# First modulation group by column halves, and the first projections by feature tile, in a two-layer diffusion backbone

## The chip, the cores and the metric

The kernel runs on one core of a Trainium2 chip, in float32. The metric is the device time of one execution in microseconds, from the first instruction to the last.

## What is computed

Two layers over 256 context tokens and 256 latent tokens, 1024 features each. Every layer modulates its normed input, runs three token mixers side by side (latent attention, neighbourhood attention, an mLSTM in both directions), merges them, and then runs 16 experts. Only the beginning of layer 0 matters here:

```python
mod = silu(c) @ w_mod[l] + b_mod[l]            # 1024 -> 6 * 1024, for the latent stream
mod_c = silu(c_ctx) @ w_mod[l] + b_mod[l]      # the same for the context stream
sh1, sc1, gt1, sh2, sc2, gt2 = split(mod, 6)
h = rmsnorm(x, g_pre1[l]) * (1.0 + sc1) + sh1
hc = rmsnorm(xc, g_pre1[l]) * (1.0 + scc1) + shc1
(cq, ckv, kr, nq, nk, nv, mq, mk, mv, mo, mg, bg) = split(h @ w_in)
gates = mg + b_ml      # 16 columns: input and forget gates of the mLSTM, two directions, four heads
```

`mq`, `mk`, `mv` are the queries, keys and values of the mLSTM (256, 256 and 512 columns of `w_in`). Its scan needs, per token, running sums of log-sigmoid of the forget gate and running maxima, which come from `mg`.

## The kernel before

The program is written engine by engine, each with its own list of instructions, and semaphores tie them together. So the order on each engine is the order of the code.

**Weights.** SP issues all weight loads in one list (`issue_order`, from `weight_loads`), mostly 1 MB each, into a ring of seven slots (`SLOTS`, `load` at L497). A load into a slot waits until the semaphore `used` has counted the load that was there before; loads are used in the order of the list. In layer 0 the list begins with eight loads of modulation group 0, 128 rows x 2048 columns each (`("mod", 0, 0, k)`, rows of 8 KB), then the block of 256 columns for `mq`, two parts of modulation group 1, the block for `mk`, a part of group 1, and the two blocks for `mv` with three parts of group 1 behind and between (`FIRST_SUMMED`, L112). A block of 256 columns is read as 1024 rows of 1 KB.

**Start of layer 0.** TensorE (L933 to L943) turns the conditioning vectors, makes the modulation products of four of the eight loads (`mod_product`: four matmuls a load, one per strip of 512 columns, each on its own 32 columns of the array and its own 32 partitions of PSUM bank 6), turns the normed x (`first_turn`, 32 transposes, copied out by ScalarE and VectorE), makes the other four, and turns the summed row (`mod_turn`). Between them VectorE adds bias and gain (`mod_row`, L1961 and L1962), and ScalarE copies the turned row to `modT` (`mod_cols`). ScalarE then scales and shifts the context half of each of the eight feature tiles of `hT`, VectorE the latent half (L1643, L2033).

**First projections.** TensorE makes `mq0` as the tiles come (`first_rows_mq0`, L964), then `gate_parts` (L977), `gate_rows`, `mq1`, `mk0`, `mk1` (through `project`, L913), then a small turn of the gate rows (`rows_tr`, L999 to L1004), then `mv` in two halves of four token tiles. `first_mods(step)` waits until VectorE has taken some parts of modulation group 1 and then counts their ring slots as free, which the next projection's first matmul signals.

**VectorE.** After the scaling it sums parts 0 and 1 of group 1 (`mod_part`, L1981 and L1978, two instructions a part), waits for the gate rows that ScalarE has copied, runs the gate chain (L2041 to L2064, ends with `rows_ready`), sums parts 2 to 7, and goes on with the mLSTM's exponents (L2082).

**Banks.** A projection's PSUM bank comes from `_assign_banks`: in turn 0 to 3, bank 7 for `nq`, `nk`, `nv`. `pj_index` numbers the projections, and a projection waits until the last one in its bank has been taken.

Of the kernel before, what the change touches and what calls it, by code (L numbers as in the profile page):

```python
# [118 lines left out]

def weight_loads(layer):  # L120
# [26 lines left out]
def ring_loads(layer):  # L147
# [30 lines left out]
def pj_index(l, name):  # L178

    if l == 0 and name in ("gate_parts", "mq0"):  # L180
        return int(name == "gate_parts")
    return l * len(PROJECTIONS) + PROJECTIONS.index(name)
# [90 lines left out]
def backbone(nc, x, c, ctx, c_ctx, w_mod, b_mod, g_pre1, g_post1, g_pre2, g_post2, w_in, g_q, g_kv, w_uq, w_ukv,  # L273
             rpb, b_ml_gates, g_ml, w_br_mla, w_br_na, w_br_ml, w_out, w_router, w_e1, w_e3, w_e2, rope, out):
    with ExitStack() as stack:
# [61 lines left out]
        gate_sum = view(21008, 2, 2, 32)  # L337
        first_acc = [view(4096, SLOT), view(6144, SLOT)]
# [115 lines left out]
        def _(sp):  # L454
# [49 lines left out]
            for l in range(2):  # L504
                n_ring, n_expert = BASE[l], BASE[l] + len(ring_loads(l))
                for (kind, lw, *a), j in issue_order(l):
# [21 lines left out]
                    if kind == "max":  # L528
                        L, half = layers[l], a[0]
                        if half == 0:  # L530
                            sp.wait_ge(sem("rows_ready"), before("rows_ready", l) + 1)
                            for d in range(2):
# [5 lines left out]
                             maxima[l, 4 * half:4 * half + 4, L.tq].rearrange("(a u) t -> a u t", a=1).to_broadcast([P, 4, nt_]))  # L538
                    elif kind == "mod":
# [274 lines left out]
        def _(pe):  # L814
# [45 lines left out]
            def merge_mods(l, u):  # L860
# [3 lines left out]
                for o, first in SUMMED[l].items():  # L864
                    if u == first + KD:
                        mod_sum(o, mod_acc)
                    if u == first + KD + 2:
                        mod_turn(o)

# [61 lines left out]
            for l, L in enumerate(layers):  # L931
                tq = L.tq
                if l == 0:  # L933
# [23 lines left out]
                def first_rows_mq0(w):  # L957

                    assert pj[0] == pj_index(0, "mq0")
                    pj[0] += 1  # L960
                    for k in range(KD):
                        pe.wait_ge(sem("n1_lat"), k + 1)
                        pe.wait_ge(sem("n1_ctx"), k + 1)
                        mm = pe.matmul(ps[:, PROJECTION_BANK[pj_index(0, "mq0")], :], w[:, k, 0:P], hT[:, k, :],  # L964
                                       start=k == 0, stop=k == KD - 1)
                    mm.then_inc(sem("proj_ready"), 1)
# [32 lines left out]
                pe.wait_ge(sem("rows_ready"), before("rows_ready", l) + 1)  # L999
                for r in range(2):  # L1000
                    for t in range(4):
                        mm = transpose(ps[:, 4, 256 * r + 64 * t:256 * r + 64 * t + 64],
                                       R3[0:64, r, t * P:(t + 1) * P], 64)
                mm.then_inc(sem("rows_tr"), 1)  # L1004
# [1590 lines left out]
```

## Time and profile before

| | |
|---|---|
| median of three runs | 1856.18 us (1854.73 to 1856.95) |
| profiled execution | 1854.27 us, its span 1852.5 us |
| mean granted clock of TensorE | 0.945 |
| TensorE matmul busy | 1628.1 us (88%) |
| VectorE / ScalarE / GpSimd busy | 614.7 / 334.7 / 164.1 us |
| moved by DMA | 528.37 MB, mean 285 GB/s |

A row of the page's last parts or of a timeline names an engine, a line of the kernel, the operation, its output and inputs, and a count. TensorE's float32 matmul shows as two instructions, called passes here. The length of a matmul row holds the pipeline's end as well, so the distance between starts is the better measure. "Idle before" is time in which the engine had nothing, with what ended it.

### The profile page before, as it was taken

The numbers are of one execution on the slowest core, as the hardware profiler recorded it, in microseconds if no ns is written. First come the engines' busy times: TensorE is split into PE (matmuls) and PEld (weight loads), VectorE is DVE, ScalarE is ACT, GpSimd is POOL, SyncE is SP. The second block draws the span as 40 slices with busy tenths as digits, with TensorE's granted clock in tenths as the row PEclk, the third lists the DMA queues.
The fourth block names the chain that finished last, engine by engine and source line by source line (L and its number), as shares of the span: only waits on it lengthen the run. The fifth ranks groups of instructions, "written<-read, shape, count | busy, mean of one in ns | idle before, by whom it ended". The sixth has DMA issues, their size and how long they took to land.

```text
span 1852.5 us, 22237 instructions
## 1 busy us (share of the span) xinstructions
PE 1628.1 (88%) x9303; PEld 907.6 (49%) x9303; DVE 614.7 (33%) x1142; ACT 334.7 (18%) x830; POOL 164.1 (9%) x211
## 2 busy tenths in 40 slices
PE   6999999999999989889788899999998666676766
PEld 2656454677784423324222477778875223232222
DVE  3755345578753213122020424345223111010101
ACT  4123344111132100100001422442020000000001
POOL 5002200344301000000000001100000000000000
PEclk9999999999999999999999999999999878686778
DMA  9525005264686999999999533236877999999996
GB/s 369 195 69 168 1 1 185 99 217 174 240 310 246 358 422 421 421 421 421 421 421 421 199 106 79 75 129 236 294 313 325 420 421 420 421 420 421 421 420 285
DMA packets 132047, 528.37 MB, mean 285 GB/s; under 512 B 9966, under 2 KB 74644, under 8 KB 76396
## 3 DMA queue, kind: packets, MB, share of 16 engines
q1 hardware_dynamic: 129260, 523.64, 71.7%
q0 software_dynamic: 2688, 3.32, 0.9%
q8 instruction: 74, 1.21, 0.3%
q14 instruction: 25, 0.20, 0.0%
HBM read 525.84 MB, written 1.07 MB: 284 GB/s over the span
## 4 chain that ended last, share of the span: by engine, by line
PE 62%; DMA 32%; DVE 3%; ACT 1%; issue 1%; SPq 0%; DVEq 0%; ACTq 0%
DMA ring<-in_w_e_dram 32%; PE ps L913 14%; PE ps L1490 9%; PE ps L1248 6%; PE ps L1325 5%; PE ps L1233 4%; PE ps L1516 4%; PE ps L1292 3%; PE ps L1188 3%; PE ps L825 2%; PE ps L1423 2%; PE ps L1056 2%; PE ps L1150 2%; PE ps L1451 1%; PE ps L1172 1%
## 5 line engine op out<-in xcount | busy, mean ns | idle before, releaser
L1490 PE MATMUL ps<-ring,arena 128*32 128x256 f32 (+1 forms) x2832 | 379.8, 514 | 106.6 <-DMA ring<-in_w_e_dram 103.7
L1490 PEld LDWEIGHTS ps<-ring,arena 128*32 128x32 f32 (+1 forms) x2832 | 122.9, 130 | 341.5 <-DMA ring<-in_w_e_dram 167.0
L1516 PE MATMUL ps<-ring,arena 128*32 128x256 f32 (+1 forms) x1496 | 207.4, 536 | 66.7 <-DMA ring<-in_w_e_dram 65.2
L913 PE MATMUL ps<-arena,ring 128*128 128x512 f32 (+1 forms) x464 | 169.0, 520 | 0.0
L1516 PEld LDWEIGHTS ps<-ring,arena 128*32 128x32 f32 (+1 forms) x1496 | 67.1, 135 | 203.4 <-issue 101.3
L2448 DVE COPY arena<-ps 32x512 f32<-32x512 f32 (+1 forms) x124 | 68.6, 553 | 276.4 <-PE ps L1516 275.1
L1889 ACT ACTIVATE arena<-ps 128x512 f32<-128x512 f32 (+1 forms) x32 | 15.7, 490 | 729.1 <-PE ps L1490 729.1
L2441 DVE TENSOR_TENSOR arena<-arena,ps 128x512 f32<-128x512 f32 (+1 forms) x32 | 17.7, 554 | 376.4 <-PE ps L1490 376.4
L1571 ACT ACTIVATE arena<-ps 128x256 f32<-128x256 f32 (+7 forms) x176 | 84.4, 485 | 248.8 <-PE ps L1248 115.1
L1978 DVE SCALAR_TENSOR_TENSOR arena<-ring,cT,arena 128x2048 f32<-128x2048 f32 x49 | 123.8, 2561 | 12.2 <-DMA ring<-in_w_mod_dram 11.4
L913 PEld LDWEIGHTS ps<-arena,ring 128*128 128x128 f32 x464 | 86.8, 190 | 74.8 <-issue 71.0
L1233 PE MATMUL ps<-arena 128*128 128x512 f32 (+1 forms) x256 | 89.0, 486 | 1.0 <-DVE arena L2211 1.0
L1325 PE MATMUL ps<-ring,arena 128*128 128x256 f32 x384 | 84.1, 380 | 1.2 <-DVE arena L2262 1.2
L913 PE MATMUL ps<-ring,arena 128*128 128x256 f32 x384 | 84.7, 380 | 0.0
L1325 PEld LDWEIGHTS ps<-ring,arena 128*128 128x128 f32 x384 | 72.6, 190 | 13.0 <-DVE arena L2262 2.4
L913 PEld LDWEIGHTS ps<-ring,arena 128*128 128x128 f32 x384 | 72.2, 190 | 9.5
L1616 ACT ACTIVATE arena<-ps 128x256 f32<-128x256 f32 (+3 forms) x84 | 37.9, 459 | 207.7 <-PE ps L913 199.5
L825 PEld LDWEIGHTS ps<-ident,arena 128*128 128x128 f32 (+2 forms) x360 | 45.8, 163 | 58.3 <-issue 40.2
L1188 PE MATMUL ps<-arena,ring 128*128 128x512 f32 (+1 forms) x192 | 70.7, 492 | 0.0
L825 PE MATMUL ps<-ident,arena 128*128 128x128 f32 (+2 forms) x360 | 62.5, 298 | 8.0 <-DVE arena L2201 3.9
L1292 PE MATMUL ps<-arena,ring 128*128 128x256 f32 x288 | 65.2, 379 | 0.0
L1233 PEld LDWEIGHTS ps<-arena 128*128 128x128 f32 x256 | 48.4, 190 | 27.5 <-issue 23.4
(256 smaller groups left out, 1677.0 us busy)
## 6 DMA issues: line engine op xcount, KB each, us to landing
ring<-in_w_e_dram SPq DMA_DIRECT2D x362, 1024.0 KB, 15.4
ring<-in_w_in_dram SPq DMA_DIRECT2D x44, 1024.0 KB, 9.8
ring<-in_w_mod_dram SPq DMA_DIRECT2D x40, 1024.0 KB, 8.4
arena<-in_w_e_dram SPq DMA_DIRECT2D x17, 1024.0 KB, 7.8
ring<-in_w_out_dram SPq DMA_DIRECT2D x8, 1024.0 KB, 11.0
arena<-in_w_mod_dram SPq DMA_DIRECT2D x8, 1024.0 KB, 13.4
arena<-in_w_br_ml_dram SPq DMA_DIRECT2D x8, 512.0 KB, 6.8
ring<-maxima SPq DMA_DIRECT2D x2, 1024.0 KB, 6.1
```

Source lines behind the costliest of these rows:

```text
L825: return pe.transpose(o, i, ident[0:n, 0:n])
L913: mm = pe.matmul(o(ps[:, PROJECTION_BANK[i], :]), a, b, start=k == 0, stop=k == len(pairs) - 1)
L1188: mm = pe.matmul(ps[:, PROJECTION_BANK[g], tq], gate_w[0][:, k, (f % 2) * P:(f % 2 + 1) * P], hT[:, k, tq], start=k == 0, stop=k == KD - 1 ...
L1233: mm = pe.matmul(ps[:, branch_bank(l, u), tq], wb[:, k0 + k, cols], src[:, k, tq], start=k == 0, stop=k == nk_ - 1)
L1248: mm = pe.matmul(o, wt[:, k, :], at[:, k, :], start=start and k == 0, stop=k == 3, skip_group_check=True)
L1292: mm = pe.matmul(ps[:, (u + half) % 3, tq], blk(wg)[:, k, half * P:(half + 1) * P], hT[:, k, tq], start=k == 0, stop=k == KD - 1)
L1325: mm = pe.matmul(ps[:, o % 6, 0:BLK], merged[:, k, t * P:(t + 1) * P], wo[nb][:, k, :], start=k == 0, stop=k == KD - 1)
L1490: mm = pe.matmul(ps[M * j:M * j + M, m, 0:NW], XSTs[l][e // GROUP % 2][:, kk, e % GROUP, 0:M], w[:, k, j * NW:(j + 1) * NW], start=kk == 0 ...
L1516: mm = pe.matmul(ps[M * j:M * j + M, 3, 0:NW], lhs, w[:, k, j * NW:(j + 1) * NW], start=kk == 0, stop=kk == KD - 1)
L1571: return act.activation(o, i, ACT.Copy)
L1978: ins = dve.scalar_tensor_tensor(out=acc[s], in0=w_slot(n), scalar=cT[:, k, s:s + 1], in1=acc[s], op0=ALU.mult, op1=ALU.add)
L2448: ins = dve.tensor_copy(Yg[ee * CAP:(ee + 1) * CAP, si, at:at + NW], ps[j * CAP:(j + 1) * CAP, 3, 0:NW])
```

## The change

The first modulation group is no longer loaded by rows but by columns. Two halves `q` hold 256 of each strip's 512 columns; a load `("modcols", q, j)` has all 1024 rows of strip `j` (1 MB in rows of 1 KB). Half 0 holds what the feature tiles 0, 1, 4, 5 need, half 1 the tiles 2, 3, 6, 7 (`HALVES`). `first_mod(q, j)` makes the eight matmuls of a load, all on the same 32 columns of the array. Row, turn, copy and scaling are done once per half. Half 0 lies wholly ahead of `first_turn`; the strips of half 1 lie among the projections.

The blocks for `mq` and `mk` leave the ring: they are loaded between the halves into `first_mq` (part of the arena) and `held`. `first_projections` goes feature tile by feature tile and makes `mq0`, `mq1`, `mk0`, `mk1` side by side in banks 0 to 3. Gate parts (bank 4) and gate rows (bank 7) come behind these four. The turn of the gate rows moves between the two halves of `mv`; `first_mods(0)` and `first_mods(1)` now follow each other directly behind the gate rows. As the first six projections have banks of their own, the turn of banks starts anew behind them. ScalarE's list follows the new order. Layer 1 is as before but for its banks.

```diff
+HALVES = ((0, 1, 4, 5), (2, 3, 6, 7))
+FIRST_FEATURES = HALVES[0] + HALVES[1]
...
-    loads = [("mod", *MOD_GROUPS[0], k) for k in range(KD)] if layer == 0 else []
+    loads = [("modcols", q, j) for q in range(2) for j in range(4)] if layer == 0 else []
...
-        loads.append(("in", layer, c, BLK))
+        if layer or c not in (C_MQ, C_MK):
+            loads.append(("in", layer, c, BLK))
...
+FIRST_PROJECTIONS = ["mq0", "mq1", "mk0", "mk1", "gate_parts", "gate_rows"]
...
-    for name in 2 * PROJECTIONS:
-        if name[:2] in ("nq", "nk", "nv"):
+    for i, name in enumerate(FIRST_PROJECTIONS + (2 * PROJECTIONS)[len(FIRST_PROJECTIONS):]):
+        if i < len(FIRST_PROJECTIONS):
+            b = (0, 1, 2, 3, 4, 7)[i]
+        elif name[:2] in ("nq", "nk", "nv"):
...
+                    elif kind == "modcols":
+                        q, strip = lw, a[0]
+                        if q == 1 and strip == 0:
+                            for w, col in ((first_mq, C_MQ), (held, C_MK)):
+                                sp.dma_start(w[:, :].rearrange("p (k n) -> p k n", k=KD),
+                                             w_in[0, :, col:col + BLK].rearrange("(k p) n -> p k n", p=P)).then_inc(sem(f"first_landed_{col}"), 16)
+                        at = MOD_GROUPS[0][1] * SLOT + 512 * strip + 256 * q
+                        load(n, w_slot(n).rearrange("p (k n) -> p k n", k=KD),
+                             w_mod[0, :, at:at + 256].rearrange("(k p) n -> p k n", p=P))
...
-            def mod_product(o, k):
-
-                w = next_slot()
-                for j in range(4):
-                    mm = pe.matmul(ps[32 * j:32 * j + 32, 6, :], cT[:, k, :], w[:, 512 * j:512 * j + 512],
-                                   start=k == 0, stop=k == KD - 1, skip_group_check=True)
+            def first_mod(q, j):
+
+                w = next_slot().rearrange("p (k n) -> p k n", k=KD)
+                for k in range(KD):
+                    mm = pe.matmul(ps[32 * j:32 * j + 32, 5 + q, 0:256], cT[:, k, :], w[:, k, :], start=k == 0, stop=k == KD - 1,
+                                   skip_group_check=True)
                 mm.then_inc(used, 1)
...
-                    for k in range(KD // 2):
-                        mod_product(0, k)
+                    for j in range(4):
+                        first_mod(0, j)
                     first_turn()
-                    for k in range(KD // 2, KD):
-                        mod_product(0, k)
-                    mod_turn(0)
+                    first_mod_turn(0)
...
+                def first_projections():
+
+                    names = FIRST_PROJECTIONS[:4]
+                    for i, k in enumerate(FIRST_FEATURES):
+                        pe.wait_ge(sem("n1_lat"), i + 1)
+                        pe.wait_ge(sem("n1_ctx"), i + 1)
+                        first_rows(k, names[:2])
+                        if i == 3:
+                            first_mod_turn(1)
+                        first_rows(k, names[2:])
+                        if i in (0, 1, 2):
+                            for j in ((0,), (1, 2), (3,))[i]:
+                                first_mod(1, j)
...
-                w = blk(next_slot())
                 if l == 0:
-                    first_rows_mq0(w)
+                    first_projections()
                     parts_of("gate_parts", lambda k: mgw[:, k, :])
...
                 project(l, "gate_rows", lambda b: b[:, :], [(gate_sum.rearrange("p f d h -> p (f d h)"), gate_parts)])
-                feature_major(l, "mq1", w, 1, tq, True)
                 if l == 0:
                     first_mods(0)
-                w = blk(next_slot())
-                for j in range(2):
-                    feature_major(l, f"mk{j}", w, j, slice(0, T), j == 1)
+                else:
+                    feature_major(l, "mq1", w, 1, tq, True)
+                    w = blk(next_slot())
+                    for j in range(2):
+                        feature_major(l, f"mk{j}", w, j, slice(0, T), j == 1)
                 if l == 0:
                     first_mods(1)
...
                     for t in range(4):
                         token_major(l, f"mv{half}{t}", w, t, t == 3)
+                    if l == 0 and half == 0:
+                        rows_turn()
                     if l == 0:
                         first_mods(2 + half)
...
+            def first_mod_row(q):
+
+                cols = slice(256 * q, 256 * q + 256)
+                dve.wait_ge(used, 4 * q + 4)
...
-                    mod_row(0)
-                    dve.wait_ge(sem("mod_col"), 1)
                     dve.wait_ge(sem("raw_lat"), KD)
-                    for k in range(KD):
-                        v = hT[:, k, CTX:T]
...
+                    for q in range(2):
+                        first_mod_row(q)
+                        dve.wait_ge(sem(FIRST_DONE[q] + "mod_col"), 1)
+                        for k in HALVES[q]:
+                            v = hT[:, k, CTX:T]
```

## Rows read from the trace of the kernel before

**Rows 1.** The page's part 4: the chain that ended last, by engine.

```profile
PE 62%; DMA 32%; DVE 3%; ACT 1%; issue 1%; SPq 0%; DVEq 0%; ACTq 0%
```

**Rows 2.** TensorE's timeline, 11 to 75 us: start, length, what, count, idle before.

```profile
11.23 1.94 PE L836 MATMUL ps<-ring,cT 128*32 128x512 f32 x8 [1.08 <-DMA ring<-in_w_mod_dram]
13.73 1.88 PE L836 MATMUL ps<-ring,cT 128*32 128x512 f32 x8 [0.57 <-DMA ring<-in_w_mod_dram]
16.84 1.06 PE L836 MATMUL ps<-ring,cT 128*32 128x512 f32 x8 [1.23 <-DMA ring<-in_w_mod_dram]
...
21.64 6.06 PE L825 MATMUL ps<-ident,arena 128*128 128x128 f32 x32
27.64 3.64 PE L836 MATMUL ps<-ring,cT 128*32 128x512 f32 x32
...
34.54 7.10 PE L964 MATMUL ps<-arena,ring 128*128 128x512 f32 x16 [1.01 <-DVE arena L2033]
41.58 1.92 PE L977 MATMUL ps<-arena,mgw 128*32 128x512 f32 x16
44.22 1.12 PE L913 MATMUL ps<-arena 128*128 128x512 f32 x2 [0.72 <-ACT arena L1616]
45.18 20.76 PE L913 MATMUL ps<-arena,ring 128*128 128x512 f32 x48
65.88 0.71 PE L825 MATMUL ps<-ident,arena 64*128 64x64 f32 x8
66.51 8.69 PE L913 MATMUL ps<-ring,arena 128*128 128x256 f32 x39
```

**Rows 3.** Stretches: length, busy PE, PEld, DVE, ACT, POOL; clock, DMA share, GB/s.

```profile
18.00:20.00 2.00, 0.22 (x4) 0.20 (x8) 0.75 (x1) 0.50 (x2) 2.00 (x5) 0.71 1.02 426
24.00:26.00 2.00, 2.00 (x12) 1.73 (x11) 0.92 (x3) 0.80 (x3) 0.00 (x0) 0.58 1.00 406
26.00:28.00 2.00, 1.96 (x16) 1.27 (x19) 1.53 (x4) 1.41 (x4) 0.13 (x1) 1.00 1.00 418
54.50:57.00 2.50, 2.50 (x7) 1.14 (x6) 2.45 (x7) 0.00 (x0) 0.00 (x0) 1.00 1.00 327
```

**Rows 4.** Timeline of TensorE, 188 us: passes on single 32-column groups.

```profile
188.40 0.59 PE L1099 MATMUL ps<-arena,sum 128*32 128x512 f32 x1
188.41 0.59 PE L1101 MATMUL ps<-arena,sum_turned 128*32 128x256 f32 x2
188.83 0.59 PE L1099 MATMUL ps<-arena,sum 128*32 128x512 f32 x1
```

**Rows 5.** Timeline of ScalarE (one row) and VectorE.

```profile
33.57 0.20 ACT L1571 ACTIVATE modT<-ps 128x32 f32<-128x32 f32 x1 [5.45 <-PE ps L825]
...
31.34 0.69 DVE L1961 TENSOR_TENSOR rows<-ps,rows 128x512 f32<-128x512 f32 x1 [3.18 <-PE ps L836]
32.07 0.75 DVE L1962 SCALAR_TENSOR_TENSOR rows<-rows,one_add 128x512 f32<-128x512 f32 x1
...
56.98 0.41 DVE L2064 TENSOR_SCALAR arena<-arena 32x512 f32<-32x512 f32 x1
57.43 18.76 DVE L1978 SCALAR_TENSOR_TENSOR arena<-ring,cT,arena 128x2048 f32<-128x2048 f32 x8
86.05 9.33 DVE L1978 SCALAR_TENSOR_TENSOR arena<-ring,cT,arena 128x2048 f32<-128x2048 f32 x4 [9.85 <-DMA ring<-in_w_mod_dram]
95.29 3.91 DVE L2082 SCALAR_TENSOR_TENSOR arena<-ring,arena,mixer_consts 128x512 f32<-128x512 f32 x8
```

**Rows 6.** Waits of TensorE, 95 to 575 us: in total, times, longest.

```profile
PE ps L825 <- DVE arena L2201: 3.2, 3, 1.3
...
PE ps L1378 <- ACT arena L1571: 0.2, 1, 0.2
```

**Rows 7.** Waits of SP's queue, whole span: in total, times, longest.

```profile
SPq L502 <- PE ps L1490: 546.9, 237, 18.7
```

**Rows 8.** SP's timeline: two transfers of w_mod.

```profile
81.05 0.81 SPq L502 DMA_DIRECT2D ring<-in_w_mod_dram  x2
```

More of the change, by code:

```diff
@@ L178, in pj_index @@
 def pj_index(l, name):
[L180 to L181 removed]
+    if l == 0 and name in FIRST_PROJECTIONS:
+        return FIRST_PROJECTIONS.index(name)
     return l * len(PROJECTIONS) + PROJECTIONS.index(name)
@@ L337, in backbone @@
         gate_sum = view(21008, 2, 2, 32)
+        first_mq = view(16400, SLOT)
         first_acc = [view(4096, SLOT), view(6144, SLOT)]
@@ L868, in merge_mods, with first_mod_turn @@
                         mod_turn(o)
+            def first_mod_turn(q):
+                pe.wait_ge(sem(FIRST_DONE[q] + "mod_row"), 1)
+                if q:
+                    pe.wait_ge(sem("first_mod_col"), 1)
+                for i in range(2):
+                    b = 2 * q + i
+                    mm = transpose(ps[:, 7, 128 * i:128 * i + 128], mod_tmp[:, 128 * b:128 * b + 128], P)
+                mm.then_inc(sem(FIRST_DONE[q] + "mod_tr"), 1)
             def mod_turn(o):
@@ L955, in _, with first_rows @@
                 pe.wait_ge(sem("wgp_ready"), before("wgp_ready", l) + 1)
-                def first_rows_mq0(w):
-                    assert pj[0] == pj_index(0, "mq0")
-                    pj[0] += 1
-                    for k in range(KD):
[L962 to L966, printed above, removed]
+                def first_rows(k, names):
+                    for name in names:
+                        w, col = (first_mq, C_MQ) if name[:2] == "mq" else (held, C_MK)
+                        pe.wait_ge(sem(f"first_landed_{col}"), 16)
+                        j = int(name[2])
+                        mm = pe.matmul(ps[:, PROJECTION_BANK[pj_index(0, name)], :], w[:, :].rearrange("p (k n) -> p k n", k=KD)[:, k, j * P:(j + 1) * P],
+                                       hT[:, k, :], start=k == FIRST_FEATURES[0], stop=k == FIRST_FEATURES[-1], skip_group_check=True)
+                        if k == FIRST_FEATURES[-1]:
+                            assert pj[0] == pj_index(0, name)
+                            pj[0] += 1
+                            mm.then_inc(sem("proj_ready"), 1)
+                def first_projections():
[10 more added lines that the diff above has]
+                                first_mod(1, j)
                 def parts_of(name, stationary):
@@ L1649, in _ @@
                 if l == 0:
-                    took_plain(mq[:, 0, tq], bank(l, "mq0")[:, tq])
+                    for c2 in range(2):
+                        took_plain(mq[:, c2, tq], bank(l, f"mq{c2}")[:, tq])
+                    for c2 in range(2):
+                        took_plain(mk[:, c2, :], bank(l, f"mk{c2}"), scale=0.125)
                     took_plain(gate_parts, bank(l, "gate_parts"))
@@ L1667, in _, with rows_turned_taken @@
                 act.activation(rA[64:128, :], rA[64:128, :], ACT.Ln, bias=1.0).then_inc(sem("log1p"), 1)
[L1669 to L1675 removed]
+                if l:
+                    took_plain(mq[:, 1, tq], bank(l, "mq1")[:, tq])
+                    for c2 in range(2):
+                        took_plain(mk[:, c2, :], bank(l, f"mk{c2}"), scale=0.125)
+                def rows_turned_taken():
+                    act.wait_ge(sem("rows_tr"), before("rows_tr", l) + 1)
+                    copy(gcol, ps[:, 4, 0:256].rearrange("p (t r) -> p t r", t=4))
+                    act.activation(enm, ps[:, 4, 256:512].rearrange("p (t r) -> p t r", t=4), ACT.Exp, scale=-1.0)\
+                        .then_inc(sem("cols_ready"), 1)
+                if l:
+                    rows_turned_taken()
                 for half in range(2):
@@ L1679, in _ @@
                                    bank(l, f"mv{half}{t}")[:, 0:256].rearrange("p (h v) -> p h v", h=2))
+                    if l == 0 and half == 0:
+                        rows_turned_taken()
                 for u in range(len(L.pairs)):
@@ L1950, in own @@
                 dve.wait_ge(sem("dve_own"), done[0])
+            def first_mod_row(q):
+                cols = slice(256 * q, 256 * q + 256)
+                dve.wait_ge(used, 4 * q + 4)
+                dve.wait_ge(sem("mod_rows_ready"), 1)
+                own(dve.tensor_tensor(mod_tmp[:, cols], ps[:, 5 + q, 0:256], b_row[:, cols], ALU.add))
+                dve.scalar_tensor_tensor(out=mod_tmp[:, cols], in0=mod_tmp[:, cols], scalar=one_add[:, 0:1], in1=g_row[:, cols],
+                                         op0=ALU.add, op1=ALU.mult).then_inc(sem(FIRST_DONE[q] + "mod_row"), 1)
             def mod_row(o):
```

51 lines of the change are left out of this document (23 added, 28 removed).

## The prediction

> **What bounds the kernel now.** I read the page first: the chain that ended last is 62% TensorE and 32% transfers [rows 1]. The transfer part lies in the expert stages, far behind the change. So the question is how much later, or earlier, the head of the program lets TensorE reach the rest. The timeline of TensorE gives the head [rows 2]: the modulation products (L836), the turning of x (L825 x32), the second half of the products, the first query projection (L964), the gate parts (L977), the gate rows (L913 x2), three more query and key projections, a small turn of the gate rows, and from 66.51 us the values (L913, 128x256). The next view [rows 3] has clock and transfer rate by stretch. In [rows 4] one sees what a product on 32 columns costs, in [rows 5] the VectorE and ScalarE steps that TensorE waits for. From 66.51 us to 575 us TensorE hardly waits: behind 95 us its idle time is 10.1 us in 13 rows, the first and last of which stand in [rows 6]. A shift at 66.51 us therefore goes through to the end, unless a later stage swallows it.
>
> **Order of work in the changed head.** TensorE: four strips of the first half, turn of x, half turn of the modulation, then per feature tile four matmuls (two query, two key), with one, two and one strips of the second half behind tiles 1, 2, 3; the second half turn inside tile 4; then gate parts, gate rows, a wait for the third partial product of group 1, values.
>
> **Products of a strip.** Before, four matmuls on the four 32-column groups ride together: 32 instructions in 3.64 us [rows 2], so 0.91 us per 1 MB of weights. After, the eight matmuls of a strip all use one column group, one after the other. In [rows 4] two passes of one matmul on one group (L1099, 512 columns) start at 188.40 and 188.83 us, 0.43 us apart, while another group (L1101) runs beside them. So a pass of 256 columns takes about 0.215 us, a strip 16 x 0.215 = 3.44 us, all eight strips 27.5 us against 7.3 us before. The lower bound is the old 0.91 us per MB, if the passes overlapped after all; the upper is 6.9 us at the lower clock. I take 3.44, since [rows 4] is the same form. The Trainium skill (TensorEngine Tiling (Array Packing), Key Properties) says that different tiles of the array work in parallel, and that changing the tiling mode drains the engine. By the first half of that rule only the neighbours at a strip's edge overlap, some 0.4 us each, which would take 2 to 3 us off.
>
> **Change of form.** A strip between full-width matmuls changes the form twice, six times in all. The one such change of before: 16 passes x 0.43 from 34.54 give 41.42, and L977 starts at 41.58 [rows 2], 0.16 us more. Six are 1.0 us.
>
> **First half.** The first product of before began at 11.23 us, when its megabyte had landed. The new strips are read in pieces of 1 KB a row. For such loads (54.5 to 57 us) the rate was 327 GB/s, against 418 with 8 KB rows [rows 3]: 3.2 against 2.5 us a megabyte. The skill (DMA: Bandwidth & Descriptors, Specifications) has pieces of 512 B and more at line rate; the trace does not agree here, and by that rule the first strip would land at 11.2 us. By the trace the first strip lands at about 11.8 us, and later ones every 3.2 us, just ahead of TensorE. The clock is low at first: the first two products took 1.94 and 1.88 us, the third 1.06 [rows 2], so at about half the rate. I take the lower level up to 15.6 us, as before: 3.8 us hold 4.4 of the eight matmuls, the rest take 1.5 us. First strip done at 17.2, then three at 3.44: 27.5 us. Before, the turn of x started at 21.64.
>
> **Turn of x.** 6.06 us before, with a clock of 0.58 between 24 and 26 us [rows 2, 3]. After, TensorE has no gap ahead of it, so the clock should be up: I take 5.0 us (not under half of the old value, not over it). That gives 32.5 us.
>
> **From there to the first feature.** Before, the last product ended at 31.28, the first feature started at 34.54: 3.3 us, made of two VectorE steps of 0.69 and 0.75, four transposes, ScalarE's copy at 33.57 and the first scaling [rows 2, 5]. Half as wide it is 0.7 less, two transposes less is 0.3 less, but now the last copies out of the turn lie ahead of it, 0.5 more: 2.8 us. First feature at 35.3 us, against 34.54. The second half's row and turn are done by VectorE and ScalarE beside tile 4's matmuls, so I cost only 0.4 us of transposes; the scaled tile 5 is there in time by 1 us. If that cover is gone it is at most 1.5 us.
>
> **Features.** 8 x 4 matmuls x 2 passes x 0.43 = 27.5 us; strips of the second half 13.8; turn 0.4; changes of form 1.0. Last key matmul at 35.3 + 42.7 = 78.0 us. Their weights come ahead of the second half's strips in the queue (landed at about 25 and 28 us), outside the ring, and cost nothing.
>
> **The gate chain.** This decides. Before, it hung on one projection: L964 ended at 41.64, the gate rows' last VectorE step (L2064) at 57.39, 15.75 us later [rows 2, 5]. After, gate parts are made behind all four projections, with the same steps: 78.0 + 15.75 = 93.8 us. Before, TensorE covered this chain with the 20.76 us of matmuls from 45.18. After, nothing is left to cover it, and there is a wait more: TensorE waits ahead of the values for the third partial product of group 1, which VectorE makes only behind the gate rows. Eight such instructions took 18.76 us [rows 5], two are 4.7. Values start at 98.5 us against 66.51: **32.0 us later**, TensorE idle for 17 us. Queued behind that wait are the values and the release of three ring slots, hence the loads of parts 5 to 7, too: before, the transfers of the last two parts were issued at 81.05 [rows 8], 14.5 us behind the start of the values, and VectorE took them up at 86.05. After, they are issued when the second half of the values starts, again 14 to 17 us behind, so VectorE ends its parts 17 us after that, and its next work (L2082, at 95.29 before) comes some 31 us behind the start of the values, about when TensorE is done with them. I add nothing for it, at most 1 us. SP's queue stands meanwhile, as it did.
>
> **Behind it.** The turn of the gate rows (0.71 us, at 65.88 [rows 2]) now lies among the values: 0.7. And TensorE comes from 17 us of idleness. After the idle time at the start, up to 11.23 us, the lower level held for about 4.4 us, and after the idle time at 18 to 20 us (0.71, later 0.58 in [rows 3]) for about 5.8 us: half of each is lost, 2.2 and 2.9. I take 2.6; the ends are 0 and 3.4. The Trainium skill (TensorE: Matmul & The Clock Gate, What's actually happening) has the low clock as the default that activity lifts; the trace agrees.
>
> **Sum.** 32.0 + 0.7 + 2.6 = 35.3 us. The profiled execution took 1854.27 us, so 1889.6; the median of the runs shown is 1.9 us above it: **1891 us**. The new rotation of PSUM banks moves each projection's bank by two; with 10.1 us of idle time in all there, I give it 1 us either way.
>
> **Rivals.**
> A. The clock stays low through the first half, as one narrow product at a time is little work. For: the clock was at 0.58 between 24 and 26 us, with TensorE busy since 21.64 at least [rows 3]. Against: it rose by 16.84 after two short bursts [rows 2]. Price: three strips at 6.9 instead of 3.44, 1.9 on the first, 1 on the turn: +13 us, 1904.
> B. Products of one group overlap, so that a strip costs 1.7 us or less, and the change does more of what it says. The first half then ends with its transfers at about 22 us, five earlier, the second is 7 to 10 shorter: -12 to -15 us, 1877. Against: [rows 4].
> C. Not slower: the delay is swallowed by the expert stages, where transfers bound 32% of the chain [rows 1]. If their stream ran from its own pace, a head that is 35 us late would cost nothing: 1856. It decides from the point where SP has issued expert weights 35 us ahead of need. Against: SP itself waits for TensorE to free slots, 546.9 us on L1490 alone [rows 7], so the stream starts as late as TensorE does. Taking all idle time between 95 and 575 us out (10.1) would not bring it back either.
> D. The gate chain does not decide, since the wait for the third part is met early. It can't be under the order of the code: VectorE does that part behind the gate rows. Without it values would start 4.7 us earlier, 1886; that is within my own range.
>
> **Numbers.** Forecast as worked out, 1883 to 1897: 0.72. A, in full or in part: 0.13. B: 0.10. C: 0.02. Something else that moves the later stages: 0.03. The range leaves out most of B, the far end of A, and C: 1878 to 1903. 0.2% of this time, 3.7 us, is about what a measurement can tell from no change. All cases but C are slower than that: slower 0.97, within 0.02, faster 0.01.
>
> **What would show it.** Right: a strip's 16 passes take 3.4 to 3.5 us; first feature near 35 us; gate rows near 81 us; L2064 near 94; TensorE idle about 17 us in one piece, ended by L1978; values from about 98; everything behind shifted by the same 35 us. Wrong: passes on one group nearer than 0.2 us; clock under 1.00 between 16 and 32 us; a shift at the first expert product or at the end that differs from the one at the values by more than 3 us.

## The result and the profile after

The changed kernel takes 1888.83 us (median, 1887.38 to 1890.20) against 1856.57 us (four runs of the kernel before, one more than above), a ratio of 1.0172 (95% interval 1.0158 to 1.0185): 32.3 us slower. The prediction was 1891 us, 1878 to 1903. The profiled execution took 1889.69 us, its span is 1887.9 us. The first row is the page's busy time of each engine, the second its chain that ended last by engine; the shares of that chain are those of [rows 1] within one point.

```profile
PE 1651.5 (87%) x9367; PEld 919.0 (49%) x9367; DVE 615.3 (33%) x1144; ACT 335.2 (18%) x831; POOL 165.7 (9%) x211
...
PE 63%; DMA 31%; DVE 4%; ACT 2%; issue 1%; SPq 0%; DVEq 0%; ACTq 0%
```

TensorE is busy 23 us longer than before, VectorE hardly longer (615.3 against 614.7). The head, in TensorE's timeline of the changed kernel (start, length, what, count, idle before), answers to [rows 2]. L855 are the strips, L844 the turns, L990 the query and key matmuls, L1020 the gate parts, L942 gate rows and values, L1089 the mLSTM's scores.

```profile
11.81 13.67 PE L855 MATMUL ps<-ring,cT 128*32 128x256 f32 x64 [1.71 <-DMA ring<-in_w_mod_dram]
25.42 4.67 PE L844 MATMUL ps<-ident,arena 128*128 128x128 f32 x32
...
33.20 1.95 PE L990 MATMUL ps<-arena 128*128 128x512 f32 x4 [1.17 <-DVE arena L2104]
...
36.80 3.64 PE L855 MATMUL ps<-ring,cT 128*32 128x256 f32 x16
...
44.00 6.26 PE L855 MATMUL ps<-ring,cT 128*32 128x256 f32 x32
...
53.82 3.64 PE L855 MATMUL ps<-ring,cT 128*32 128x256 f32 x16
...
73.17 1.88 PE L990 MATMUL ps<-arena,held 128*128 128x512 f32 x4
74.98 1.92 PE L1020 MATMUL ps<-arena,mgw 128*32 128x512 f32 x16
77.62 1.13 PE L942 MATMUL ps<-arena 128*128 128x512 f32 x2 [0.72 <-ACT arena L1667]
95.65 16.28 PE L942 MATMUL ps<-ring,arena 128*128 128x256 f32 x64 [16.90 <-DVE arena L2048]
111.86 0.71 PE L844 MATMUL ps<-ident,arena 64*128 64x64 f32 x8
...
127.14 1.99 PE L1089 MATMUL ps<-arena 64*128 64x512 f32 x8 [0.57 <-ACT arena L1667]
```

One gap stands out. The first feature starts at 33.20 us, 1.3 us sooner than before. The narrow strips of the second half stand between the features and take 3.6, 6.3 and 3.6 us. The last key matmul ends at 75.05, the gate rows at 78.75, and then TensorE idles for 16.90 us, ended by VectorE at L2048, the partial products of group 1. VectorE, in its own timeline, answers to [rows 5].

```profile
63.73 4.61 DVE L2048 SCALAR_TENSOR_TENSOR arena<-ring,cT,arena 128x2048 f32<-128x2048 f32 x2
81.63 0.69 DVE L2112 SCALAR_TENSOR_TENSOR arena<-arena 64x512 f32<-64x512 f32 x1 [13.29 <-ACT arena L1717]
...
90.38 0.41 DVE L2135 TENSOR_SCALAR arena<-arena 32x512 f32<-32x512 f32 x1
90.82 18.77 DVE L2048 SCALAR_TENSOR_TENSOR arena<-ring,cT,arena 128x2048 f32<-128x2048 f32 x8
118.17 9.33 DVE L2048 SCALAR_TENSOR_TENSOR arena<-ring,cT,arena 128x2048 f32<-128x2048 f32 x4 [8.59 <-DMA ring<-in_w_mod_dram]
127.42 3.91 DVE L2153 SCALAR_TENSOR_TENSOR arena<-ring,arena,mixer_consts 128x512 f32<-128x512 f32 x8
```

From 68.34 to 81.63 us VectorE itself has nothing to do: parts 0 and 1 are done, and the gate rows aren't there. The gate chain ends at 90.79, part 2 at about 95.5, and TensorE starts at 95.65. Clock and transfer rate by stretch (columns as in [rows 3]):

```profile
12.00:14.00 2.00, 2.00 (x6) 0.79 (x5) 0.18 (x1) 1.94 (x5) 0.57 (x1) 1.00 1.10 346
16.00:18.00 2.00, 2.00 (x15) 1.08 (x12) 0.85 (x2) 1.91 (x7) 0.80 (x2) 1.00 1.11 276
20.00:22.00 2.00, 2.00 (x12) 1.07 (x12) 0.00 (x0) 0.00 (x0) 1.88 (x6) 1.00 1.11 347
84.00:88.00 4.00, 0.00 (x0) 0.00 (x0) 3.86 (x5) 0.00 (x0) 0.00 (x0) 0.50 0.00 0
96.00:100.00 4.00, 4.00 (x10) 3.15 (x10) 4.00 (x2) 0.00 (x0) 0.00 (x0) 0.50 0.55 154
```

The clock fell to 0.50 while TensorE idled, and stayed there for the first 4.5 us of values. In the first row the clock column reads 1.00, yet only six passes ran in 2 us, where 12 ran between 20 and 22 us: they start 0.43 us apart, twice the later step, up to about 15 us. I go by the passes there. Transfers in rows of 1 KB ran at 346 GB/s.

**Where the time went.** Values start 29.1 us late (95.65 against 66.51). The scores start at 127.14 against 94.97 before, 32.2 us late: 0.7 for the turn that moved in between, 2.3 for the clock. Behind that nothing is added or taken in the mixers of layer 0: the output projection's first matmul is 32.1 us late, its last one, in layer 1, 33.4 (L1325 before, L1376 after; the line's first and last start stand in the row). The two profiled spans differ by 35.4 us. What comes on top of 32.2 lies behind the first of these, at the expert stages and later, and single executions differ by as much there: the kernel of experiment 5, whose values start when those of the kernel before do, has a span of 1857.8 us against 1852.5. The medians differ by 32.3.

```profile
L1325 PE MATMUL ps<-ring,arena x384: 379/379/483, 491.8 to 1380.3; 128*128 128x256 f32 x192
```

```profile
L1376 PE MATMUL ps<-ring,arena x384: 379/379/483, 523.9 to 1413.7; 128*128 128x256 f32 x192
```

### The profile page after: what moved, and what is told of

It is laid out like the page before. It is cut to its first block, busy times and chain, and to the rows that moved or that the text cites. A ratio compares the mean times of both kernels' runs of the same rounds, so it can differ in the third digit from the quotient of the medians.

```text
span 1887.9 us, 22367 instructions
## 1 busy us (share of the span) xinstructions
PE 1651.5 (87%) x9367; PEld 919.0 (49%) x9367; DVE 615.3 (33%) x1144; ACT 335.2 (18%) x831; POOL 165.7 (9%) x211
## 3 DMA queue, kind: packets, MB, share of 16 engines
q8 instruction: 74, 1.21, 0.3%
## 4 chain that ended last, share of the span: by engine, by line
PE 63%; DMA 31%; DVE 4%; ACT 2%; issue 1%; SPq 0%; DVEq 0%; ACTq 0%
DMA ring<-in_w_e_dram 31%; PE ps L942 13%; PE ps L1541 8%; PE ps L1299 6%; PE ps L1376 4%; PE ps L1284 4%; PE ps L1567 4%; PE ps L1343 3%; PE ps L1239 3%; PE ps L844 2%; PE ps L1474 2%; PE ps L1107 2%; PE ps L1502 2%; PE ps L990 1%; PE ps L1201 1%; PE ps L855 1%
## 5 line engine op out<-in xcount | busy, mean ns | idle before, releaser
L1541 PE MATMUL ps<-ring,arena 128*32 128x256 f32 (+1 forms) x2832 | 378.7, 512 | 101.5 <-DMA ring<-in_w_e_dram 98.4
L1541 PEld LDWEIGHTS ps<-ring,arena 128*32 128x32 f32 (+1 forms) x2832 | 122.5, 130 | 337.1 <-DMA ring<-in_w_e_dram 165.3
L942 PE MATMUL ps<-arena,ring 128*128 128x512 f32 (+1 forms) x416 | 148.3, 512 | 0.0
L2048 DVE SCALAR_TENSOR_TENSOR arena<-ring,cT,arena 128x2048 f32<-128x2048 f32 x49 | 123.8, 2561 | 9.4 <-DMA ring<-in_w_mod_dram 8.6
L942 PEld LDWEIGHTS ps<-arena,ring 128*128 128x128 f32 x416 | 77.7, 190 | 64.1 <-issue 60.3
L942 PE MATMUL ps<-ring,arena 128*128 128x256 f32 x384 | 87.2, 387 | 16.9 <-DVE arena L2048 16.9
L942 PEld LDWEIGHTS ps<-ring,arena 128*128 128x128 f32 x384 | 73.7, 194 | 27.8 <-issue 17.7
L1376 PE MATMUL ps<-ring,arena 128*128 128x256 f32 x384 | 84.1, 380 | 1.2 <-DVE arena L2333 1.2
L1376 PEld LDWEIGHTS ps<-ring,arena 128*128 128x128 f32 x384 | 72.6, 190 | 13.0 <-DVE arena L2333 2.4
L844 PEld LDWEIGHTS ps<-ident,arena 128*128 128x128 f32 (+2 forms) x360 | 44.1, 159 | 57.4 <-issue 39.0
L1239 PE MATMUL ps<-arena,ring 128*128 128x512 f32 (+1 forms) x192 | 70.7, 492 | 0.0
L844 PE MATMUL ps<-ident,arena 128*128 128x128 f32 (+2 forms) x360 | 60.8, 291 | 8.3 <-DVE arena L2272 3.9
L1284 PEld LDWEIGHTS ps<-arena 128*128 128x128 f32 x256 | 48.4, 190 | 27.5 <-issue 23.4
## 6 DMA issues: line engine op xcount, KB each, us to landing
arena<-in_w_mod_dram SPq DMA_DIRECT2D x8, 1024.0 KB, 13.7
```

Of the source, the lines that this page charges most:

```text
L844: return pe.transpose(o, i, ident[0:n, 0:n])
L942: mm = pe.matmul(o(ps[:, PROJECTION_BANK[i], :]), a, b, start=k == 0, stop=k == len(pairs) - 1)
L1239: mm = pe.matmul(ps[:, PROJECTION_BANK[g], tq], gate_w[0][:, k, (f % 2) * P:(f % 2 + 1) * P], hT[:, k, tq], start=k == 0, stop=k == KD - 1 ...
L1284: mm = pe.matmul(ps[:, branch_bank(l, u), tq], wb[:, k0 + k, cols], src[:, k, tq], start=k == 0, stop=k == nk_ - 1)
L1376: mm = pe.matmul(ps[:, o % 6, 0:BLK], merged[:, k, t * P:(t + 1) * P], wo[nb][:, k, :], start=k == 0, stop=k == KD - 1)
L1541: mm = pe.matmul(ps[M * j:M * j + M, m, 0:NW], XSTs[l][e // GROUP % 2][:, kk, e % GROUP, 0:M], w[:, k, j * NW:(j + 1) * NW], start=kk == 0 ...
```

## The experiments

Each ratio is taken from all runs of both kernels, with the kernel before measured in the same round, and is not quite the quotient of the medians. The median of the kernel before was 1857.31 us for experiments 1, 2, 3 and 5, 1857.36 for 4 and 6, and 1857.89 for 7 and 8.

**1. VectorE's spare time used for the parts.** The 16.9 us of idleness have two candidates: the late gate chain, and the wait for part 2, which the code puts behind it.

```diff
-                    for k in FIRST_SUMMED[0]:
+                    for k in range(4):
                         mod_part(1, k)
...
-                    for k in range(FIRST_SUMMED[0][-1] + 1, KD):
+                    for k in range(4, KD):
                         mod_part(1, k)
```

> The changed kernel, but VectorE sums parts 0 to 3 of modulation group 1 ahead of the gate chain (it idles there for 13.3 us), not parts 0 and 1 only. Theory (the wait for part 2 behind the gate chain leaves TensorE idle for 16.9 us, and the lower clock behind it costs 2.3): TensorE goes from the gate rows at 78.75 us straight to the values, clock 1.00 there, the mLSTM scores (L1089 in the changed kernel, 127.1 us) come at 107.7, and the whole ends 19 us before the changed kernel, near 1869.5 us. Rival (the late gate chain itself binds, the part only adds its own 4.7 us): 1884 us, with TensorE still idle until the chain ends at 90.8.

Measured: 1870.75 us, ratio to the kernel before 1.0078 (1.0063 to 1.0093), where the changed kernel has 1.0172. TensorE's timeline of this kernel:

```profile
33.27 3.62 PE L990 MATMUL ps<-arena 128*128 128x512 f32 x4 [1.17 <-DVE arena L2104]
...
79.38 1.13 PE L942 MATMUL ps<-arena 128*128 128x512 f32 x2 [0.72 <-ACT arena L1667]
80.34 13.98 PE L942 MATMUL ps<-ring,arena 128*128 128x256 f32 x64
...
109.53 1.99 PE L1089 MATMUL ps<-arena 64*128 64x512 f32 x8 [0.56 <-ACT arena L1667]
...
120.79 2.50 PE L1107 MATMUL ps<-arena 128*128 128x129 f32 x20 [1.37 <-DVE arena L2171]
```

The values follow the gate rows without a gap, though the gate chain is as late as it was. So it is the wait for the part that cost the 16.9 us, and the clock behind it; the chain's lateness is hidden under the values (it ends at 92.55 us here, and the turn that needs it starts at 94.25). The scores come 1.8 us later than I expected, since in this execution the clock was at 0.50 under the first features (stretch of 33.4 to 36.8 us, next row). Behind the scores, the last row above shows a wait that the changed kernel doesn't have, 1.37 us for VectorE. The total is 1.3 us above the theory's and far from the rival's 1884.

```profile
33.40:36.80 3.40, 3.40 (x5) 1.34 (x6) 0.70 (x2) 1.08 (x3) 0.29 (x1) 0.50 1.09 345
```

**2. Strips of the second half together.** `first_mods_together` takes all its slots first, and then goes through the feature tiles with one matmul on each column group.

```diff
-                        if i in (0, 1, 2):
-                            for j in ((0,), (1, 2), (3,))[i]:
-                                first_mod(1, j)
+                        if i == 2:
+                            first_mods_together(1, range(4))
...
+            def first_mods_together(q, js):
+
+                ws = [next_slot().rearrange("p (k n) -> p k n", k=KD) for j in js]
+                for k in range(KD):
+                    for j, w in zip(js, ws):
+                        mm = pe.matmul(ps[32 * j:32 * j + 32, 5 + q, 0:256], cT[:, k, :], w[:, k, :], start=k == 0, stop=k == KD - 1,
+                                       skip_group_check=True)
+                        if k == KD - 1:
+                            mm.then_inc(used, 1)
```

> The changed kernel, but the four strips of the second half are multiplied together behind feature tile 3, feature tile by feature tile with one matmul on each of the four column groups. Theory (passes on one column group run one after the other, on four groups side by side): the 128 passes take 3.6 us in place of 13.2, values and everything behind come 10 us sooner, near 1879 us. Rival (the strips wait for their transfers, or narrow products cost their columns wherever they are): 1887 to 1889 us, with the products still 10 us and more.

Measured: 1881.14 us, ratio 1.0131 (1.0113 to 1.0149), 7.7 us less than the changed kernel's median. TensorE's timeline, and the clock of one stretch:

```profile
46.55 3.66 PE L864 MATMUL ps<-ring,cT 128*32 128x256 f32 x64
...
88.39 16.72 PE L952 MATMUL ps<-ring,arena 128*128 128x256 f32 x64 [16.90 <-DVE arena L2057]
```

```profile
33.00:39.00 6.00, 5.98 (x7) 2.52 (x8) 0.85 (x3) 1.24 (x3) 0.44 (x1) 0.50 1.07 318
```

(The expectation says 128 passes; four strips have 64.) From their start to the next matmul they take 3.6 us; in the changed kernel the same steps add up to 13.3 (3.57, 6.19, 3.57). The term for the narrow products is shown, 9.7 us of it. Values start only 7.3 us earlier, as the clock was at 0.50 from 33 to 39 us in this execution: three tiles took 13.5 us (33.02 to 46.55) in place of 10.3. The total is 2 us above the theory's 1879 and 6 below the rival's range.

**3. Both.**

> Both edits of the two kernels above. Theory: they add up, since one takes TensorE's work and the other its idle time: values at about 69 us against 66.5 in the kernel before, the scores near 98 against 95.0, and 1859.5 us, 3 us above the kernel before. Rival (something else in the change costs more than 3 us, such as the other banks or the later loads of the ring): 1863 us or more. Should the clock or the transfers in the expert stages swallow small shifts: 1856.5.

Measured: 1862.25 us, ratio 1.0036 (1.0021 to 1.0052). By the medians that is 4.9 us above the kernel before, by the ratio 6.7; one of the six runs took 1868.76 us.

```profile
45.33 3.66 PE L864 MATMUL ps<-ring,cT 128*32 128x256 f32 x64
...
70.11 13.98 PE L952 MATMUL ps<-ring,arena 128*128 128x256 f32 x64
...
99.30 1.99 PE L1098 MATMUL ps<-arena 64*128 64x512 f32 x8 [0.56 <-ACT arena L1676]
...
110.39 2.50 PE L1116 MATMUL ps<-arena 128*128 128x129 f32 x20 [1.21 <-DVE arena L2180]
```

```profile
95.58 9.33 DVE L2057 SCALAR_TENSOR_TENSOR arena<-ring,cT,arena 128x2048 f32<-128x2048 f32 x4 [3.90 <-DMA ring<-in_w_mod_dram]
```

By the medians the two edits take 26.6 us of the 32.3. The median lies between the theory and the rival. What is left shows in the marks. The scores are at 99.30, 4.3 us late: the first feature comes 1.4 us sooner than in the kernel before, the second half's strips cost 3.6, the low clock under the first tile 1.7 (5.2 us in place of 3.5), and 0.4 is turn and changes of form. Then there is a new wait of 1.21 us for VectorE, whose parts 6 and 7 waited 3.9 us for their transfers.

**4. The first half together.**

```diff
-                    for j in range(4):
-                        first_mod(0, j)
+                    first_mods_together(0, range(4))
```

> The changed kernel, but the first half's four strips are multiplied together once the fourth has landed, one matmul on each column group. Theory (the first half is set by its transfers, the last landing at 21.8 us; the narrow strips hide under them and keep the clock up): the products start at 21.8 us with the clock at its lower level, take up to 6.9 us in place of 3.6, the turn of x starts 2 to 3.5 us later than at 25.4, first feature at 35.5 to 37, total 1891 to 1893 us. Rival (narrow products cost 10 us here as in the second half): the turn starts earlier than at 25.4 and the total falls to 1880 us or less; without any effect of the clock it is 1889 us.

Measured: 1889.45 us, ratio 1.0171 (1.0152 to 1.0190), the same as the changed kernel.

```profile
21.99 5.30 PE L864 MATMUL ps<-ring,cT 128*32 128x256 f32 x64 [11.81 <-DMA ring<-in_w_mod_dram]
27.22 4.67 PE L844 MATMUL ps<-ident,arena 128*128 128x128 f32 x32
...
35.00 3.16 PE L999 MATMUL ps<-arena 128*128 128x512 f32 x4 [1.17 <-DVE arena L2113]
```

The strips take 5.30 us instead of 13.67, and win nothing: they can't start before the fourth strip has landed. The turn starts at 27.22 instead of 25.42, the first feature at 35.00. The order of events is the theory's, but its size is missed: the turn is 1.8 us later and not 2 to 3.5, and the total is that of the case without any effect of the clock, 1889 us, 0.6 above the changed kernel's median. So the narrow order as such cost nothing in the first half, where it hides under the transfers, and 9.7 us in the second. Experiments 6 and 8 show that another order of the first half still wins 1 to 2 us.

**5. The banks alone,** in the kernel before.

```diff
-    for name in 2 * PROJECTIONS:
-        if name[:2] in ("nq", "nk", "nv"):
+    for i, name in enumerate(2 * PROJECTIONS):
+        if i < 6:
+            b = (0, 4, 7, 1, 2, 3)[i]
+        elif name[:2] in ("nq", "nk", "nv"):
```

> The kernel before with the changed kernel's banks only: the first six projections in banks 0, 4, 7, 1, 2, 3, and the turn starting anew behind them, so that every later projection lies two banks away. Theory: no effect, 1856.6 us within 1 us, all marks of TensorE at their old times. Rival (the shifted turn makes or removes waits for banks): a shift of 1 us or more that appears behind 95 us and grows in layer 1.

Measured: 1856.81 us, ratio 1.0000 (0.9989 to 1.0012).

```profile
66.38 27.89 PE L915 MATMUL ps<-ring,arena 128*128 128x256 f32 x128
94.84 1.99 PE L1040 MATMUL ps<-arena 64*128 64x512 f32 x8 [0.56 <-ACT arena L1618]
```

Values and scores start within 0.2 us of the kernel before. Behind 240 us the marks of this execution are 1.7 us late, and later more, which by the letter is the rival's sign. But it is the clock: it reads 0.50 from 240.3 to 243.7 us, where it reads 1.00 in the kernel before, and TensorE's waits between 95 and 575 us have the same lengths in both (3.2, 1.1, 0.7, 0.7, 0.6 us and less; one of 1.0 at the window's end falls out). With equal totals, the banks are out.

**6. Pairs round the turn.** On top of both edits, strips 0 and 1 ride together ahead of the turn of x, strips 2 and 3 behind it.

```diff
-                    for j in range(4):
-                        first_mod(0, j)
+                    first_mods_together(0, range(2))
                     first_turn()
+                    first_mods_together(0, range(2, 4))
```

> The kernel with both edits (parts 0 to 3 ahead of the gate chain, second half's strips together), and the first half's strips in two pairs that ride together, strips 0 and 1 ahead of the turn of x, strips 2 and 3 behind it. Theory (the head is bound by what TensorE has to do before the first feature; the turn fits while strips 2 and 3 land): first feature near 31 us in place of 33.2, scores at 96 to 97.5 us, 1858 to 1860 us, 1 to 3 us above the kernel before. Rival (the lower clock at the start eats it, since TensorE then starts at 14.8 us and not at 11.8): first feature at 33 us or later and 1862 us as with both edits.

Measured: 1861.92 us, ratio 1.0026 (1.0016 to 1.0036).

```profile
14.92 6.20 PE L864 MATMUL ps<-ring,cT 128*32 128x256 f32 x32 [4.79 <-DMA ring<-in_w_mod_dram]
...
25.65 3.65 PE L864 MATMUL ps<-ring,cT 128*32 128x256 f32 x32
...
32.03 1.96 PE L1000 MATMUL ps<-arena 128*128 128x512 f32 x4 [1.17 <-DVE arena L2113]
...
109.51 2.50 PE L1116 MATMUL ps<-arena 128*128 128x129 f32 x20 [2.21 <-DVE arena L2180]
```

The first feature comes at 32.03, 1.1 us sooner and not 2. The first pair takes 6.20 us where the second takes 3.65: it starts from idleness, at the lower rate. The scores (97.42) are 1.9 us sooner than in experiment 3, and 1.0 of that is given back in the last row: TensorE waits 2.21 us for VectorE in place of 1.21. The total is the rival's, 1862 us, though its late first feature (33 us or later) did not come: the median is 4.6 us above the kernel before, against 4.9 with both edits. In these two executions the sooner TensorE is, the more this wait shows.

**7. Parts 6 and 7 loaded ahead of the maxima.** This is to take the new wait away. In the list these two loads stood behind that of the running maxima (`maxima`), which the gate chain has to write first. Now they stand ahead of it; in `first_mods` step 2 counts its two loads as passed but frees their slots only one step later, so that nothing more is waited for. The next projections (`u` 1 and 4 in the code) are changed to fit.

```diff
-FIRST_SUMMED = [(0, 1), (2,), (3,), (4, 5), (6, 7), (), ()]
+FIRST_SUMMED = [(0, 1), (2, 3), (4, 5), (6, 7), (), (), ()]
...
-                if ks:
-                    pe.wait_ge(sem("mod_part"), ks[-1] + 1)
-                    taken[0] += len(ks)
+                taken[0] += len(ks)
+                if step != 2:
+                    pe.wait_ge(sem("mod_part"), (2, 4, 0, 6)[step])
                     slot_done[0] += len(ks)
```

> The kernel with both edits, and its parts 6 and 7 of modulation group 1 are loaded ahead of the maxima, so that VectorE does not wait for them (3.9 us in the kernel with both edits). Theory (what this kernel loses between the scores, 4.3 us late, and the next ones, 5.8 us late, is TensorE waiting 1.2 us for VectorE's exponents, which come late behind parts 6 and 7): that wait goes, the shift stays at 4.3 us, total 1860.5 to 1861 us, 1.5 us below the kernel with both edits. Rival (VectorE's own work sets the exponents): no change, 1862.2 us.

Measured: 1861.08 us, ratio 1.0015 (1.0006 to 1.0024) against 1.0036 (1.0021 to 1.0052) for both edits. The intervals overlap a little, so the totals alone hardly part the theory from the rival: by the medians it is 3.2 us above the kernel before, against 4.9. The traces do part them.

```profile
82.91 18.77 DVE L2056 SCALAR_TENSOR_TENSOR arena<-ring,cT,arena 128x2048 f32<-128x2048 f32 x8
101.59 3.92 DVE L2161 SCALAR_TENSOR_TENSOR arena<-ring,arena,mixer_consts 128x512 f32<-128x512 f32 x8
```

```profile
99.86 1.99 PE L1098 MATMUL ps<-arena 64*128 64x512 f32 x8 [0.56 <-ACT arena L1675]
...
109.57 2.40 PE L1116 MATMUL ps<-arena 128*128 128x129 f32 x20
```

VectorE's parts 4 to 7 run through without a wait, its exponents (L2161) start when TensorE is at the scores, and TensorE's wait is gone: the row of 20 products that followed a wait of 1.21 us before now follows at once. The scores are 4.9 us late and not 4.3, since the first half's strips took 0.5 us longer in this execution; the total is within 0.1 us of where the theory had it.

**8. All of it,** with strips 0 and 1 one by one as they land, the turn, and strips 2 and 3 together.

```diff
-                    for j in range(4):
+                    for j in range(2):
                         first_mod(0, j)
                     first_turn()
+                    first_mods_together(0, range(2, 4))
```

> The same, and strips 0 and 1 of the first half each alone as they land, the turn of x, then strips 2 and 3 together. Theory (TensorE starts at 11.8 us, so its clock is up for the turn; the first feature comes at 30.5 us in place of 33.2): scores at 95 to 96 us against 95.0 in the kernel before, total 1856.5 to 1858.5 us, the same as the kernel before within what can be measured. Rival (the first feature can't be had before 32 us, since short gaps around it drop the clock): 1860 us.

Measured: 1858.73 us, ratio 1.0005 (0.9995 to 1.0015): no difference from the kernel before can be shown.

```profile
11.86 8.76 PE L855 MATMUL ps<-ring,cT 128*32 128x256 f32 x32 [1.63 <-DMA ring<-in_w_mod_dram]
20.55 4.67 PE L844 MATMUL ps<-ident,arena 128*128 128x128 f32 x32
...
43.22 3.66 PE L864 MATMUL ps<-ring,cT 128*32 128x256 f32 x64 [1.14 <-DMA ring<-in_w_mod_dram]
...
97.19 1.99 PE L1099 MATMUL ps<-arena 64*128 64x512 f32 x8 [0.56 <-ACT arena L1676]
```

The first feature starts at 31.54, 1 us later than I had it, and the second half's strips wait 1.14 us for their last transfer. The scores are still 2.2 us late. So even cured, the new order only gets back to where it began: it brings the first feature 3.0 us forward, and pays with 3.6 us of second-half strips that before lay ahead of it, 1.1 for their transfer, and 0.5 for turn and changes of form. The total lies 0.2 us above the theory's range while first feature and scores both miss theirs by more than 1 us, so the total alone would flatter it.

## Why the prediction was right

The range and the sign held, and the mechanism is the one named. Not every term held. Step by step, as the prediction put them:

| step | predicted | measured |
|---|---|---|
| first strip starts | 11.8 us | 11.81 |
| first half ends, turn starts | 27.5 | 25.42 |
| turn of x | 5.0 us | 4.67 |
| from there to the first feature | 2.8 | 3.11 |
| first feature | 35.3 | 33.20 |
| features, strips, turn, changes of form | 42.7 us | 41.85 |
| last key matmul to the end of the gate chain | 15.75 us | 15.74 |
| part 2 | 4.7 us | 4.9 |
| values start | 98.5 (+32.0) | 95.65 (+29.1) |
| small turn among the values | 0.7 us | 0.7 |
| lower clock behind the gap | 2.6 us | 2.3 |
| scores late by | 35.3 us | 32.2 |

**The step that was off** is the first half: 2.1 us too long, two thirds of the whole error of 3.1. Two things were mis-sized. The lower rate (six instructions between 12 and 14 us in the row above) lasted until about 15 us, not until 15.6. And at each edge between two strips some passes of both ran beside each other: between 16 and 18 us the row above has 15 instructions, between 20 and 22 us, on one group alone, 12. The size follows from the whole: 64 passes of 0.2146 us are 13.7 us at the full rate and about 15.2 with three us at half of it, and they took 13.6, so the three edges gave 1.6 us. I had priced that overlap, at 2 to 3 us for all eight strips, from the Trainium skill (TensorEngine Tiling (Array Packing), Key Properties: different tiles of the array work in parallel), but left it out of the sum. Only four edges have a strip on both sides, the fourth between the two strips behind tile 2: 6.19 us for 32 passes that alone take 6.87, and 7.0 with the change of form. That is the 0.8 us by which the features' term was too long. That tiles work in parallel holds at the strips' edges, the trace agrees, and experiment 2 shows it where all four groups take turns: 3.6 us for four strips.

**Changes of form** were set at 0.16 us each. Behind the first strip group the step is 0.14 us (36.80 to 40.37 less 16 passes of 0.2146), and the four passes ahead of the group and behind it take 1.81 and 1.82 us where later ones take 1.72. That is 0.33 us for two changes, as forecast. The drain that the Trainium skill names in the same section (changing the tiling mode drains the engine) is no more than that here.

**The transfers**: I took 3.2 us a megabyte at 1 KB rows; the rate was 346 GB/s, 3.0 us. It changed nothing, since TensorE was slower than that.

**The gate chain** was named as what decides. Experiment 1 sharpens this: the chain alone, as late as it is, costs nothing; the wait for part 2 behind it does. The prediction put both under one heading, and its case D, that without the wait the values would start 4.7 us earlier, was wrong: without it they start 15.3 us earlier (80.34), since no other wait for the chain stands ahead of them.

**What I left at nothing** (later loads of parts 6 and 7) was nothing in the changed kernel: VectorE's exponents start at 127.42 us, with the scores. It became a wait of 1.2 to 2.2 us as soon as the gap was closed (experiments 3 and 6).

**The rivals.** A fell: the clock stayed up from about 15 us through the whole first half, narrow products or not. B fell but for the edges. C fell: the delay at the scores, 32.2 us, is the delay at 524 us and 33.4 us late in layer 1. The medians differ by 32.3.

**The sign for being wrong, and some luck.** The prediction called a shift at the first expert product or at the end wrong if it differed from the one at the values by more than 3 us. It does: 29.1 at the values, 32.8 at the first expert product (L1490 at 579.2 us, now L1541 at 612.0), 35.4 at the end. The sign was badly set, as the prediction's own sum puts 3.3 us between the values and what follows. Set against the scores (32.2), the expert product agrees, and the end of two single executions says little, as experiment 5 shows. For the same reason the forecast for the profiled execution, 1889.6 us against 1889.69, is a lucky hit: the head was 3.1 us too long, and the spans differ by 3.2 us more than the scores do. The forecast for the median is 2.2 us too high. The term for the clock had an upper end of 3.4 us with no row behind it; the measured 2.3 lies near the 2.6 taken.

## What to carry to other kernels

Matmuls that use 32 columns of the array cost as much as wide ones unless their neighbours in the queue use the other column groups (here 16 passes on one group took 3.57 us, and 64 passes on four groups 3.6); put the group in the inner loop wherever the data is there already, and go strip by strip only where the transfers set the pace anyway. When work is regrouped, look for every wait that was covered by the work that moved: here the 20.7 us of query and key matmuls had covered a wait that no line of the change touched, and an idle engine beside it (VectorE, 13.3 us) could have met it ahead of time. A kernel with little slack behind its head hands a delay through to the end undiminished, so it can be read at one mark behind the change.

## What the runs showed of the hardware that I had not expected

The clock fell in a place where TensorE was not idle for long. In experiments 1 to 4 and 7 it was at the lower level under the first features (for 3.4 us in experiment 1, for 6 and more in experiment 2), behind some 3 us in which TensorE had only two transposes to do; in the profiled execution of the changed kernel, with the same gap at the same place, it was not. The instructions up to that place are the same in experiments 1, 2, 3 and 7 and in the changed kernel, so this differs from execution to execution. It costs 1.7 to 3.2 us and adds to the spread. The Trainium skill (TensorE: Matmul & The Clock Gate, What you observe and What's actually happening) says of the clock's rise that its place varies from run to run; here its fall does too. The kernel with everything in it shows one more fall, at 242.3 us:

```profile
238.00:242.30 4.30, 2.33 (x12) 1.45 (x11) 2.12 (x7) 1.50 (x6) 0.00 (x0) 1.00 0.00 0
242.30:245.70 3.40, 3.40 (x7) 1.64 (x6) 1.37 (x5) 1.30 (x5) 0.00 (x0) 0.50 0.01 2
```

Ahead of it TensorE was busy for only 2.33 of 4.30 us, as it waited twice for VectorE (1.3 and 0.6 us) between short instructions. Experiments 3, 5 and 6 show the same fall (from 245.0, 240.3 and 245.4 us). The kernel before was busy for 2.32 of 4.30 us ahead of the same work and kept 1.00 behind it. What decides between the two stays open.
